# State-space and attention stage of a decoder trunk: u through DRAM unit by unit, transfers issued by SyncE, sample columns beside the chunks, sample softmaxes side by side

**Profile.** The page is one execution under the profiler, slowest core; times in us unless marked ns, Lnnn a source line. Parts: engine busy times, 40 slices in busy tenths (PEclk is TensorE's granted clock), DMA queues, the critical chain, the costliest instruction groups (busy, mean ns, idle before and its releaser), DMA issues.

```text
span 3007.5 us, 41063 instructions
## 1 busy us (share of the span) xinstructions
PE 2742.4 (91%) x16759; PEld 2610.3 (87%) x16759; DVE 1498.9 (50%) x1650; ACT 576.7 (19%) x879; POOL 1019.8 (34%) x404
## 2 busy tenths in 40 slices
PE   8857676998999999999899999996899999999997
PEld 6857455988999999999898989995889999999996
DVE  3935166372443344437466666667263443244437
ACT  4000154140000000004334333334140000000002
POOL 2414001628676666642000000000324444444442
PEclk9976577999999999999999999997899999999999
DMA  3151200326333223331311111120201111111112
GB/s 133 36 94 43 65 1 6 121 80 213 116 112 112 105 106 119 117 121 39 146 72 52 71 66 64 71 72 21 94 29 49 50 42 42 48 42 49 42 42 72
DMA packets 89027, 223.73 MB, mean 74 GB/s; under 512 B 22919, under 2 KB 38312, under 8 KB 88760
## 3 DMA queue, kind: packets, MB, share of 16 engines
q1 hardware_dynamic: 45504, 165.70, 15.6%
q10 hardware_dynamic: 43400, 56.32, 6.2%
HBM read 163.34 MB, written 58.61 MB: 74 GB/s over the span
## 4 chain that ended last, share of the span: by engine, by line
PE 60%; DVE 9%; ACT 3%; issue 2%; DMA 0%; POOL 0%; DVEq 0%; ACTq 0%; SPq 0%; POOLq 0%
PE ps L322 40%; PE ps L1630 6%; PE ps L1691 3%; PE ps L331 3%; DVE lev L1757 2%; ACT lev L1884 2%; DVE h_lo L682 2%; PE ps L402 2%; PE ps L435 1%; PE ps L449 1%; DVE ck L1757 1%; PE ps L1731 1%; DVE ssq L660 1%; DVE cum L1757 1%; DVE raw L1757 1%
## 5 line engine op out<-in xcount | busy, mean ns | idle before, releaser
L244 POOL TENSOR_TENSOR w_hi<-w_raw,ones 128x1024 fp32r<-128x1024 f32 x148 | 363.1, 2454 | 1846.2 <-PE ps L322 876.7
L322 PE MATMUL ps<-a_hi,w_hi 128*128 128x352 f32 x1896 | 617.0, 325 | 29.2 <-DVE u_p L982 11.3
L322 PE MATMUL ps<-a_hi,w_lo 128*128 128x352 f32 x1896 | 614.7, 324 | 0.0
L322 PE MATMUL ps<-a_lo,w_hi 128*128 128x352 f32 x1896 | 612.3, 323 | 0.0
L246 POOL TENSOR_TENSOR w_lo<-w_raw,w_hi 128x1024 fp32r<-128x1024 f32 x148 | 426.7, 2883 | 11.6
L322 PEld LDWEIGHTS ps<-a_hi,w_hi 128*128 128x128 f32 x1896 | 359.1, 189 | 31.4 <-DVE u_p L982 11.6
L322 PEld LDWEIGHTS ps<-a_lo,w_hi 128*128 128x128 f32 x1896 | 361.4, 191 | 0.0
L322 PEld LDWEIGHTS ps<-a_hi,w_lo 128*128 128x128 f32 x1896 | 359.1, 189 | 0.0
L322 PE MATMUL ps<-h_hi,w_hi 128*128 128x352 f32 x1056 | 343.7, 325 | 6.8 <-POOL w_lo L246 6.8
L322 PE MATMUL ps<-h_hi,w_lo 128*128 128x352 f32 x1056 | 341.6, 323 | 0.0
L322 PE MATMUL ps<-h_lo,w_hi 128*128 128x352 f32 x1056 | 340.0, 322 | 0.0
(11 more groups left out here) (294 smaller groups left out, 4515.3 us busy)
## 6 DMA issues: line engine op xcount, KB each, us to landing
w_raw<-w SPq DMA_DIRECT2D x156, 512.0 KB, 3.4
p_raw<-w SPq DMA_DIRECT2D x32, 512.0 KB, 4.3
w_hi_scratch<-p_hi SPq DMA_DIRECT2D x32, 512.0 KB, 2.7
w_lo_scratch<-p_lo SPq DMA_DIRECT2D x32, 512.0 KB, 3.5
w_hi<-w_hi_scratch SPq DMA_DIRECT2D x32, 512.0 KB, 3.7
w_lo<-w_lo_scratch SPq DMA_DIRECT2D x32, 512.0 KB, 4.6
x_scratch<-x ACTq DMA_DIRECT2D x16, 528.0 KB, 3.5
x<-x_scratch ACTq DMA_DIRECT2D x16, 528.0 KB, 8.0
```

The lines of the kernel that those rows point to most:

```text
L244: pool.tensor_tensor(hi, whole, bc(ones[:, 0:P], 1, KC), ALU.mult).then_inc(hi_made, 1)
L322: mm = pe.matmul(tiles[:, t], wt[:, b, w], at_[:, k, cols], start=(n == 0 and i == 0), stop=(n == len(ks) - 1 and i == 2))
```

**Starting point.**

| | us |
|---|---|
| three runs, median (lowest to highest) | 3005.94 (3003.26 to 3008.14) |
| profiled execution, its own time | 3009.57 |
| its span | 3007.5 |

**Reference program.**

```python
proj = rms_norm(x) @ w_in_even                # 1280 columns: u 512, q 512, k 128, v 128
# S5 on u: 32 groups of 16 channels, a complex state of 64 numbers per group
h[t] = abar * h[t-1] + bb @ u[t];   y[t] = re(c @ h[t]) + d * u[t]
g = gelu(y);   a_out = g * sigmoid(g @ w_glu)
# attention: 8 heads of 64, 2 key-value heads, window 128, a sink per head, T5 bias
p = softmax(concat([q @ k.T / 8 + bias, sink]));   b_out = p[..., :-1] @ v
mix = concat([a_out, b_out]) @ w_out_even
```

**Patch.**

- u goes to DRAM unit by unit while the projection runs: SyncE issues three transfers after `load` of blocks 4 to 7, and reads all four back after block 8. The order of channels inside a unit is changed by permuting weight rows and columns on the way into the kernel, so that the rows read back and the rows of g are contiguous.
- The 8 sample columns lie ahead of the 128 chunks in `u_c` and in `h_st`, whose sample part is h0. `y_of` is done once for 136 columns, 32 times, in six trios of three group pairs (the last has one).
- TensorE transposes `in_st` first, then interleaves the quarters with the two halves of `lags` and the sample states. GpSimd adds the direct term; both halves are copied by ScalarE. The Toeplitz transfers are shared by SyncE and ScalarE.
- SyncE issues the loads and outputs of the attention and the way of g to DRAM and back, quarter by quarter.
- The sample queries of both key-value heads have tiles and PSUM banks of their own and go step by step together. v is transposed ahead of the last GELU, and ScalarE takes over the copies of v and of the transposed sample probabilities.

```diff
 def sp_weights:
+  n0 = FIRST_BLOCK["out_even"]                       # 12
+  for n in range(n0):
+      load(n, n, n % 2)
+      if 4 <= n < 8: sp_u_out(sp, n - 4)
+      elif n == 8:   sp_u_in(sp)
+  sp_at_loads(sp)
+  for b in range(2): load(n0 + b, n0 + b, b)
+  toep_rows(sp, range(4)); sp_k_outs(sp); sp_g(sp)
+def sp_u_out(sp, u):
+  sp.wait_ge(in_evac, LOOKBACK + u + 1)
+  sp.dma_start(step_rows(io["u_scratch"], u, 0, CH, DB, NU), u_p[:, u, 0:SEQ]...)
+  for z in range(0, CH, DS):
+      sp.dma_start(step_rows(io["u_scratch"], u, z, z + DS, 0, DB), u_p[:, u, SEQ:T]...)
+def sp_u_in(sp):
+  sp.wait_ge(u_out, 16 * 3 * 4)
+  for u in range(4): sp.dma_start(group_cols(u), chunk_rows(io["u_scratch"], u)).then_inc(u_in, 16)
+def sp_at_loads(sp):
+  sp.wait_ge(prepared, 1); sp.wait_ge(in_evac, LOOKBACK + 10); sp.wait_ge(own_out, 16 * NKV * G)
+  ...                                                 # the same seven loads
+def sp_g(sp):
+  for q in range(4):
+      sp.wait_ge(y_read, 2 * ((4 * q + 3) // 3 + 1))
+      sp.dma_start(chunk_rows(io["g_scratch"], q), group_cols(q)).then_inc(g_out[q], 16)
+  for q in range(4):
+      sp.wait_ge(g_out[q], 16)
+      ...                                             # two reads into u_p[:, q]
 def pe_s5(pe):                                        # transposes of in_st, then:
+  pe.wait_ge(turned_out, 1); pe.wait_ge(u_in, 16 * 4); pe.wait_ge(turned_out_a, 1)
+  quarter_in(0); lag(0); quarter_in(1)
+  pe.wait_ge(lags_out, 1); lag(1); pe.wait_ge(lags_out, 2)
+  for r in range(2): mm = state_in(7, r, 0, GP, slice(64, P), slice(0, DB), r * P, DB)
+  mm.then_inc(vs_done, 1)
+  quarter_in(2)
+  pe.wait_ge(toep_in, 16 * CH); pe.wait_ge(h0_placed, 1)
+  trio_out(0); quarter_in(3)
+  for g in range(1, TRIOS): trio_out(g)
+def trio_out(g):
+  last = min(3 * g + 3, GP)
+  pe.wait_ge(h_ready, (last - 1) // 4 + 1)
+  if g >= 2: pe.wait_ge(y_read, 2 * (g - 1))
+  elif g == 1: pe.wait_ge(vs_read, 1)
+  ...                                                 # three matmuls of 136 columns per group
 def vec_s5(dve, c):
+  dve.wait_ge(turned, 1); ...                         # copy to in_ch, memset toep, h0 into h_st
+  quarter(0); quarter(1); sample_states(); quarter(2); quarter(3)
 class StatesOnPool:
+  for par in range(2):
+      pool.wait_ge(lags_out, par + 1)
+      pool.tensor_tensor(lags[:, par, :, 0:SC], ..., d_diag[...], ALU.add).then_inc(lags_ready, 1)
 def act_s5(act):
+  ...                                                 # in_ch, then both halves of lags
+  toep_rows(act, range(4, CH))
+  for g in range(TRIOS):
+      act.wait_ge(y_done, g + 1)
+      for par in range(2): act.activation(u_c[:, 6 * g + par:...:2], ps[...], ACT.Gelu_apprx_tanh)
-  act_at_loads(act)
-  ...                                                 # 12 + 1 transfers of g
 def pe_attention(pe):
+  ...                                                 # eight transposes of v
+  pe.wait_ge(y_read, 2 * TRIOS)
+  for kv in range(NKV): ...                           # scores of both heads
+  for kv in range(NKV): pe.wait_ge(norm_done, kv + 1); ...     # transposes of both
+  for kv in range(NKV): pe.wait_ge(pt_read_s, 2 * (kv + 1)); ...   # outputs of both
 def vec_attention(dve, c):
+  for kv in range(NKV): soften_sample(kv)
+  for kv in range(NKV): norm_sample(kv)
```

More of the change, by code:

```diff
@@ L1009, in pe_s5 @@
             pe.wait_ge(in_evac, LOOKBACK + 10)
[L1011 to L1020, removed]
             for r in range(2):
@@ L1036, in state_in @@
                 return mm
-            for r in range(2):
-                mm = state_in(4, r, 0, GP, slice(64, P), slice(NCH, NU), r * P, DB)
-            mm.then_inc(v_done, 1)
-            def y_of(out, i, par, m, urhs, hr, hi):
-                rows = slice(par * 64, par * 64 + 64)
-                pe.matmul(out, toep[:, par, i, 0:m], urhs, start=True, stop=False)
-                pe.matmul(out, out_st[rows, 0, i, 1:L].rearrange("p k c -> p (k c)")[:, 0:m], hr[rows], start=False, stop=False)
-                return pe.matmul(out, out_st[rows, 1, i, 1:L].rearrange("p k c -> p (k c)")[:, 0:m], hi[rows],
-                                 start=False, stop=True)
@@ new lines, in trio_out @@
+            def trio_out(g):
+                last = min(3 * g + 3, GP)
+                pe.wait_ge(h_ready, (last - 1) // 4 + 1)
+                if g >= 2:
+                    pe.wait_ge(y_read, 2 * (g - 1))
+                elif g == 1:
+                    pe.wait_ge(vs_read, 1)
+                for i in range(3 * g, last):
+                    for par in range(2):
+                        rows = slice(par * 64, par * 64 + 64)
+                        out = ps[:, 4 + 2 * (g % 2) + par, (i - 3 * g) * NU:(i - 3 * g + 1) * NU]
+                        pe.matmul(out, toep[:, par, i], u_c[:, 2 * i + par], start=True, stop=False)
+                        for r in range(2):
+                            mm = pe.matmul(out, out_st[rows, r, i, 1:L].rearrange("p k c -> p (k c)"),
+                                           h_st[rows, r, i, 0:NU], start=False, stop=(r == 1))
+                mm.then_inc(y_done, 1)
@@ new lines, in pe_s5 @@
+            pe.wait_ge(turned_out, 1)
+            pe.wait_ge(u_in, 16 * 4)
+            pe.wait_ge(turned_out_a, 1)
+            quarter_in(0)
+            lag(0)
+            quarter_in(1)
+            pe.wait_ge(lags_out, 1)
+            lag(1)
+            pe.wait_ge(lags_out, 2)
+            for r in range(2):
+                mm = state_in(7, r, 0, GP, slice(64, P), slice(0, DB), r * P, DB)
+            mm.then_inc(vs_done, 1)
+            quarter_in(2)
+            pe.wait_ge(toep_in, 16 * CH)
@@ L1077, in vec_s5 @@
+            pe.wait_ge(h0_placed, 1)
+            trio_out(0)
+            quarter_in(3)
+            for g in range(1, TRIOS):
+                trio_out(g)
         def vec_s5(dve, c):
```

350 lines of the change are left out of this document (177 added, 173 removed).

**Estimate beforehand.** It took a serial stage in which no engine is full, between input projection and first prompt block, as the bound. 70.5 up to the last GELU plus 21.7 in the sample queries, 92.2 off 3005.94, gave 2914; range 2890 to 2943.

**Outcome.** New time over old: 0.9737, so faster.

| | before | after |
|---|---|---|
| median of 4 runs each, us | 3007.04 (3003.26 to 3015.78) | 2930.93 (2910.94 to 2944.31) |
| profiled execution, its span, us | 3009.57, 3007.5 | 2924.52, 2922.2 |
| mean granted clock of the profiled one | 0.937 | 0.951 |
| last GELU of the stage, end | 332.55 | 268.08 |
| first prompt block on VectorE | 383.97 | 292.30 |

The ratio is 0.9737, 95% interval 0.9707 to 0.9767. The profiled executions differ by 85.05. The four times of after spread over 33 us, those of before over 13. The shorter two of after (2910.94, 2924.52) had a mean clock of 0.955 and 0.951, the longer two (2937.34, 2944.31) 0.945 and 0.944.

What follows compares the result with a forecast made beforehand.

Steps and rivals of the forecast that it cites:

- rival A: Chunk outputs: the clock stays at half through the trios, last GELU at 284, time 2936; chance 0.23.
- `toep` complete near 217: Sign of being right: the Toeplitz blocks in `toep` are complete near 217, when trio 0 can start.
- VectorE's idle before quarter 3: Sign of being wrong: VectorE idle for over 8 before it takes quarter 3; quarter 3 was reckoned 4.2 late.
- u and its way: During the projection: SyncE's portions of u cost 6.0 per unit, hidden by some 20 of slack, so nothing.
- Rival E: SyncE's portions of u hold its list and weight loads come late; 3034 with 50 per unit; chance 0.03.
- 3.6 for a half of `lags`: TensorE's lag products, ahead of the Toeplitz transfers: 7.2 for 128 records, so 3.6 a half.
- the Toeplitz fill: Transfers ahead of trio 0: issue of 13.14 halved to 6.6 on two engines, about 5 to land, complete at 217.
- rival B: The Toeplitz fill is no faster on two engines: trio 0 and quarter 3 6.5 later, time 2920.5; chance 0.13.
- Sample states: VectorE's seven operations between quarters 1 and 2: about 2.2, from a row of 1.27 for four.
- The trios: Chunk outputs after quarter 3, which brings full clock: 26 x 1.1 = 28.6, last GELU 262, 70.5 saved.
- Sample queries: From last GELU to first prompt block, both heads side by side: 29.7 against 51.4, 21.7 saved.
- up to 8 more: Sample queries: if TensorE is at full clock its part halves, up to 8 more gained.

Runs made afterwards that it cites:

- the repeated run: The changed kernel once more with no edit: 2918.30 median of 5 (2909.79 to 2922.85), ratio 0.9686.

**Why the prediction was right, step by step.**

It forecast 2914 and 92.2 saved, for an execution whose trios run at full clock. The two profiles of the changed kernel are such executions: 2924.52 and 2922.85, with 91.7 and 93.4 saved up to the first prompt block. The median of the first series is 17 above the forecast, that of the second 4. Two things stand between: some 6.6 given back behind the stage, and rival A in a part of the executions, which is inferred (below under the trios). Of the prediction's own signs, `toep` complete near 217 did not come (224.51), and VectorE's idle before quarter 3 was at the bound of 8: 7.73, and 8.32 in the repeated run.

| step | predicted | measured after |
|---|---|---|
| transposes done | 187.4 | 184.98 |
| quarter 0 at VectorE | 193.2 | 190.50 |
| first half of `lags` | 196.8 | 197.72 |
| second half | 202.6 | 206.84 |
| copy and addition done | 205.3 | 209.53 |
| Toeplitz issue done | 211.9 | 218.06 |
| trio 0 can start | 217 | 224.51 |
| quarter 3 done | 232 | 239.31 |
| last GELU | 262 | 268.08 |
| first prompt block | 291.7 | 292.30 |

**u and its way: right.** SyncE's portions took 5.01 for unit 0 (1.23 + 3.78), then 1.72, 2.41 and 2.30, against 6.0 reckoned. Rival E had no ground. What the early send is worth with the rest of the change in place is 14 to 16, by the kernel that sends u late; the 47.8 by which quarter 0 reached VectorE earlier (238.34 to 190.50) include more, ScalarE's list and the transposes among it.

**The mis-sized term: 3.6 for a half of `lags`.** I halved the 7.2 of the earlier trace rows. But the 128 records took 7.2 there with products of the upper and of the lower rows in turn; the 64 records of a half on one set of rows take 7.3 and 7.2. The kernel that takes turns again, in rows and banks, shows what the order is worth: 3.68. Twice 3.6, of which the earlier transposes paid some 3, is the 4.2 by which the copy is late.

**The second mis-sized term: the Toeplitz fill, 11.6 predicted, 14.9 measured.** I halved the issue to 6.6 and added 5 to land. The issue took 8.4 on each engine, trio 0 started 6.4 behind its end, and the fill as a whole is as long as it was on one engine, 14.9. In every kernel here that shares it and whose TensorE waits for it, it takes 14.8 to 15.8. So the sharing saved ScalarE 4.7 of issuing and nothing of the wait: rival B's mechanism. It cost half of B's 6.5, 3.3, which with the 4.2 of `lags` makes the 7.5 by which trio 0 is late. B has more because it adds 5 to land behind the whole issue, where the rows of before have 1.7 from the last issue's end (225.69) to its landing.

The Trainium skill, "DMA: Bandwidth & Descriptors", "Issuing engines are not separate DMA queues", says that issuing on several engines saves only issue time. The traces agree: issuing fell from 13.14 to 8.4, and the fill stayed at 14.9.

**Sample states: 2.2 predicted, 7.4 measured** (215.84 to 223.25; 4.36, 2.56 and 0.42). I had extended a row of 1.27 for four operations to seven. When that row was taken GpSimd was idle, and here its operations run from 209.49 to 225.25. That this is the cause is argued, not tested. In the kernel before, too, operations of one shape that do not read PSUM take longer beside GpSimd: 0.69 at 239.79, ahead of its first operation, and 1.68 at 247.88, beside it. It cost the end nothing here, since VectorE waits for quarter 3 anyway; with the `lags` in turn and quarter 3 behind the wait it became the gap of 2.74, which was gone when these operations stood behind quarter 3.

**The trios: right in the profile, not in every execution.** 26 `y_of` took 28.2 (239.25 to 267.5), against 28.6. The reason given, a quarter product directly ahead brings the clock up, stood its tests: with quarter 3 ahead of a wait or ahead of narrow products the trios stayed at half for 62 us; with quarter 3 directly ahead of trio 0 they came to full clock in all four profiles that have it so, and lost it in one of them, behind the wait of 2.74. But with trio 0 between the wait and quarter 3, as the change has it, the same instructions came to full clock in five profiles and stayed at half in one, that of the kernel with serial heads. At 26 x (1.95 - 1.085) = 22.5 this is the size of the gaps between the two groups of times there and with the lag products in turn (25 and 19, from the highest of one to the lowest of the other), and of the gap between the means of the changed kernel's two shorter and two longer runs (2917.7 and 2940.8, 23). That those longer runs had half-clock trios I infer from their mean clock and this profile; no trace of one of them was taken.

The Trainium skill, "TensorE: Matmul & The Clock Gate", part 1, lets sustained activity release the clock. The traces agree in part: where quarter products stood ahead without a stop the trios came to 1.00 in all profiles but one, and unbroken chunk outputs behind a stop or behind narrow products stayed at 0.50 for 63 us.

**Sample queries: 29.7 predicted, 24.2 measured.** The softmax fronts were right (9.7 against 9.8). What the prediction had left open as "up to 8 more" came in part: the scores ran at full clock, right behind the trios, and the outputs nearly so (0.94 from 285.8 to 290.6); the transposes between them, behind VectorE's division, ran at 0.50. Against the earlier trace rows the two heads' transposes cost what two cost before, and 16 records of outputs 2.2 and 2.0 instead of 3.68:

```profile
281.77 4.10 PE L1353 MATMUL ps<-ident,prob_s 128*128 128x128 f32 x18 [4.21 <-DVE prob_s L1424]
285.81 2.21 PE L1359 MATMUL ps<-prob_st,c_v 128*64 128x128 f32 x16
```

Of the 27.2 saved here, 9.9 are there with serial heads at half clock already (51.4 to 41.5), with v transposed early among their reasons; side by side is worth 13.9 (41.5 to 27.7), and what is left, 3.4, goes with the clock.

So an error of +6.1 at the last GELU and one of -5.5 behind it cancel. That the forecast of the first prompt block is off by 0.6 is luck; its steps are off by ten times that.

**The parts.** Undone one at a time, by their first prompt block: the attention's transfers on SyncE 29, u early 14, heads side by side 14. The rest of 91.7, some 35, belongs to the new order of the stage (sample columns beside the chunks, quarters and trios interleaved), which was not undone by itself, and parts need not add up.

**What to carry to other kernels.**

Where a stage is a chain, put the products that bring the clock up behind the last wait and directly ahead of the long run, and keep that run free of waits: trios that started 4 us earlier and met a wait of 2.74 ended 16 later. A group's time belongs to the order in which its products stood; when a change splits a group, look whether the split separates what stood in turn. Price a set of transfers from the first issue to the last landing: spreading the issue over two engines shortened the issue and left that at 14.9. And when a kernel's times fall into two groups with different mean clocks, compare profiles of both before judging an edit of a few us.

**What the runs showed that was not expected.**

- Gaps of 2.74 and 6.21 in chunk outputs that ran at 1.00 were each followed by 0.50 to the end of the stage, and so was one of 15.35.
- The clock fell from 1.00 to 0.50 without any gap, during 4.7 us of products of 8 columns, TensorE busy throughout.
- 64 records of products on one half of the rows take as long (7.2 to 7.3) as 128 that alternate between the halves, and between banks (7.2).
- Eight transfers issued by two engines side by side are complete no sooner (14.9) than issued by one (14.9).
- VectorE's operations of the sample states took 4.36 for four beside GpSimd in this stage and 5.32 in the kernels that start the Toeplitz fill earlier, against 1.27 for four before the change.
- Prompt blocks whose TensorE windows rose from 0.71 to 0.93 did not get shorter (113.8 and 117.8); they hold 16 extra products.
